# Two passes of VectorE that write a layer norm finished into x, in place of a normalized copy that is scaled at the split

### Which function is being tuned?

```python
def layernorm(x, g, b):
    mu = x.mean(-1, keepdims=True)
    var = jnp.square(x - mu).mean(-1, keepdims=True)
    return (x - mu) * lax.rsqrt(var + LN_EPS) * g + b

for i in range(DEPTH):          # DEPTH = 2
    x = layernorm(DN_ALPHA * x + 0.5 * swiglu(x, ffn_w13[i, 0], ffn_w2[i, 0]), ln_g[i, 0], ln_b[i, 0])   # ln0_i
    y = hybrid_mixer(x, ...)
    x = layernorm(DN_ALPHA * x + y, ln_g[i, 1], ln_b[i, 1])                                               # ln1_i
    x = layernorm(DN_ALPHA * x + 0.5 * swiglu(x, ffn_w13[i, 1], ffn_w2[i, 1]), ln_g[i, 2], ln_b[i, 2])    # ln2_i
```

### Which lines change?

The final norm and the layer norms but the last are written by what was `norm_out`, now `norm_natural`: for a layer norm one pass forms (x - mean) * gain into `xn` (it needs no root), a second one xn * root + bias into `x`, each in two halves of 512 columns; the final norm is one pass. The transposes read `x`. The leading part is then a plain copy and the remainder one subtraction. `natural`, its waits and its semaphore are gone. Each half signals `xn_ready`, four times a norm, and the transposes of each two groups wait for their half.

```diff
-XN = 3
+XN = 4
-            tsplit("final", *gain_of("final"))
+            tsplit("final")
-                tsplit(f"ln0_{i}", *gain_of(f"ln0_{i}"))
+                tsplit(f"ln0_{i}")
...
-            def natural(name, part):
-
-                step_no, t = divmod(part, TT)
-                if part == 0:
-                    dve.wait_ge(sem("gain_in"), 32 * (naturals[name] + 1))
-                if step_no == 0:
-                    ins = V_.tensor_tensor(x[:, t, :], xn[:, t, :], gb[:, 0, :], ALU.mult)
-                else:
-                    ins = V_.tensor_tensor(x[:, t, :], x[:, t, :], gb[:, 1, :], ALU.add)
...
-            def norm_out(name, t):
+            def norm_natural(name, t, ready):
 
                 dve.wait_ge(sem("gain_in"), 32 * (naturals[name] + 1))
                 halves = (slice(0, PN), slice(PN, D))
+                if name == "final":
+                    dve.wait_ge(sem("root_ready"), TT * norms[name] + t + 1)
+                    for c in halves:
+                        V_.scalar_tensor_tensor(x[:, t, c], x[:, t, c], nrm[:, 3, t:t + 1], gb[:, 0, c], ALU.mult, ALU.mult).then_inc(sem(ready), 1)
+                    return
                 for c in halves:
                     step(V_.scalar_tensor_tensor(xn[:, t, c], x[:, t, c], mv[:, t, 0:1], gb[:, 0, c], ALU.subtract, ALU.mult))
                 dve.wait_ge(sem("root_ready"), TT * norms[name] + t + 1)
                 for n, c in enumerate(halves):
                     step.settle(1 - n)
-                    V_.scalar_tensor_tensor(x[:, t, c], xn[:, t, c], nrm[:, 3, t:t + 1], gb[:, 1, c], ALU.mult, ALU.add).then_inc(sem("out_ready"), 1)
+                    V_.scalar_tensor_tensor(x[:, t, c], xn[:, t, c], nrm[:, 3, t:t + 1], gb[:, 1, c], ALU.mult, ALU.add).then_inc(sem(ready), 1)
...
-                    if bias is not None:
-                        for k in range(2):
-                            kk = 2 * g + k
-                            step(V_.tensor_scalar(hbuf[:, n % 2, k], leading[:, k], bias[:, kk:kk + 1], None, ALU.subtract))
-                        leading = hbuf[:, n % 2]
...
-                    if nat is not None and j in (2, 4, 6, 8)[:2 if nat == "final" else 4]:
-                        natural(nat, j // 2 - 1)
...
+                src = x if name in naturals else xn
                 for t in range(TT):
-                    pe.wait_ge(sem("xn_ready"), XN * norms[name] + t + 1)
                     for g in range(4):
-                        if t and g == 2:
-                            pe.wait_ge(sem("xn_ready"), XN * norms[name] + XN)
+                        if g % 2 == 0:
+                            pe.wait_ge(sem("xn_ready"), XN * norms[name] + 2 * t + g // 2 + 1)
                         for k in range(2):
-                            ins = nc.tensor.transpose(trp[g][:, (2 * k + t) * P:(2 * k + t + 1) * P], xn[:, t, (2 * g + k) * P:(2 * g + k + 1) * P], ident)
+                            ins = nc.tensor.transpose(trp[g][:, (2 * k + t) * P:(2 * k + t + 1) * P], src[:, t, (2 * g + k) * P:(2 * g + k + 1) * P], ident)
```

More of the change, by code:

```diff
@@ L685, in next_gain @@
                 n = naturals[name]
-                pool.wait_ge(sem("xnat_ready"), n + 1)
+                pool.wait_ge(sem("xn_ready"), XN * (norms[name] + 1))
                 load_gain(order[n + 1])
@@ L1068, in squares @@
                     if n < 2:
-                        act.wait_ge(sem("xnat_ready"), naturals[f"ln0_{i}"] + 1)
+                        act.wait_ge(sem("xn_ready"), XN * (norms[f"ln0_{i}"] + 1))
                     else:
@@ L1218, in _ @@
                 gemm(f"wo{i}", lambda j, u: None)
-                tsplit(f"ln1_{i}", *gain_of(f"ln1_{i}"))
+                tsplit(f"ln1_{i}")
                 ffn(3 + 2 * i)
                 if i < DEPTH - 1:
-                    tsplit(f"ln2_{i}", *gain_of(f"ln2_{i}"))
+                    tsplit(f"ln2_{i}")
         @block.vector
@@ L1278, in moments, with norm @@
                     V_.scalar_tensor_tensor(nrm[:, 0, one], nrm[:, 2, one], eps, mv[:, t, 1:2], ALU.add, ALU.add).then_inc(sem("var_ready"), 1)
-            def norm(name, center=False, ts=range(TT)):
+            def norm(name, ts=range(TT)):
                 for t in ts:
@@ L1284, in norm @@
                     for c in (slice(0, D),) if t == 0 else (slice(0, PN), slice(PN, D)):
-                        if center:
-                            ins = V_.tensor_scalar(xn[:, t, c], x[:, t, c], mv[:, t, 0:1], nrm[:, 3, t:t + 1], ALU.subtract, ALU.mult)
-                        else:
-                            ins = V_.tensor_scalar(xn[:, t, c], x[:, t, c], nrm[:, 3, t:t + 1], None, ALU.mult)
-                        ins.then_inc(sem("xn_ready"), 1)
-            def natural(name, part):
-                step_no, t = divmod(part, TT)
-                if part == 0:
-                    dve.wait_ge(sem("gain_in"), 32 * (naturals[name] + 1))
-                if step_no == 0:
-                    ins = V_.tensor_tensor(x[:, t, :], xn[:, t, :], gb[:, 0, :], ALU.mult)
-                else:
-                    ins = V_.tensor_tensor(x[:, t, :], x[:, t, :], gb[:, 1, :], ALU.add)
[L1300 to L1303, removed]
-            def norm_out(name, t):
+                        ins = V_.tensor_scalar(xn[:, t, c], x[:, t, c], nrm[:, 3, t:t + 1], None, ALU.mult)
+                        ins.then_inc(sem("xn_ready"), 1 if t else 2)
+            def norm_natural(name, t, ready):
                 dve.wait_ge(sem("gain_in"), 32 * (naturals[name] + 1))
                 halves = (slice(0, PN), slice(PN, D))
+                if name == "final":
[3 more added lines that the diff above has]
+                    return
                 for c in halves:
@@ L1313, in norm_out, with tsplit @@
                     step.settle(1 - n)
-                    V_.scalar_tensor_tensor(x[:, t, c], xn[:, t, c], nrm[:, 3, t:t + 1], gb[:, 1, c], ALU.mult, ALU.add).then_inc(sem("out_ready"), 1)
-            def tsplit(name, gain=None, bias=None, groups=range(4), to=xT):
+                    V_.scalar_tensor_tensor(x[:, t, c], xn[:, t, c], nrm[:, 3, t:t + 1], gb[:, 1, c], ALU.mult, ALU.add).then_inc(sem(ready), 1)
+            def tsplit(name, gain=None, groups=range(4), to=xT):
                 to_hi, to_lo = to[:, :, 0, :], to[:, :, 1, :]
@@ L1327, in tsplit, with add_to_x @@
                     leading = to_hi[:, ks, :].bitcast(F32)
-                    if bias is not None:
-                        for k in range(2):
-                            kk = 2 * g + k
-                            step(V_.tensor_scalar(hbuf[:, n % 2, k], leading[:, k], bias[:, kk:kk + 1], None, ALU.subtract))
-                        leading = hbuf[:, n % 2]
                     for k in range(2):
                         kk = 2 * g + k
-                        if bias is not None:
-                            step.settle(1 - k)
                         V_.scalar_tensor_tensor(to_lo[:, kk, :], tr[:, k], gain[:, kk:kk + 1], leading[:, k],
                                                 ALU.mult, ALU.subtract).then_inc(sem("xlo_ready"), 1)
-            def add_to_x(name, to, eps, center=False, scale=None, nat=None):
+            def add_to_x(name, to, eps, center=False, scale=None):
                 def add(u, j, ts):
@@ L1349, in evacuate @@
                         wait_filled(dve, u)
-                        if nat is not None:
-                            dve.wait_ge(sem("xnat_ready"), naturals[nat] + 1)
                         add(u, j, slice(0, TT)).then_inc(*freed(u))
@@ L1360, in evacuate @@
                     moments(0, eps, center)
[L1361 to L1364, removed]
+                    normed(0)
                     wait_filled(dve, u)
@@ L1369, in evacuate, with normed, ffn @@
                     moments(1, eps, center)
-                    if to:
-                        norm(to, center, range(1, TT))
+                    normed(1)
+                def normed(t):
+                    if to is None:
+                        norm_natural(f"ln2_{DEPTH - 1}", t, "out_ready")
+                    elif to in naturals:
+                        norm_natural(to, t, "xn_ready")
                     else:
-                        norm_out(f"ln2_{DEPTH - 1}", 1)
+                        norm(to, range(t, t + 1))
                 return evacuate
             def turned(name, to=xT):
-                tsplit(name, *gain_of(name), groups=range(2), to=to)
+                gain = None if name in naturals else gain_of(name)[0]
+                tsplit(name, gain, groups=range(2), to=to)
                 split_lo(late.pop(0))
-                tsplit(name, *gain_of(name), groups=range(2, 4), to=to)
+                tsplit(name, gain, groups=range(2, 4), to=to)
                 late_splits()
-            def ffn(f, to, eps, center=False, scale=None, nat=None):
+            def ffn(f, to, eps, center=False, scale=None):
                 def gate(j, u):
@@ L1420, in hidden @@
```

(14 more changed lines are left out.)

### What does the profiler show before the change?

The page is one execution under the profiler, slowest core; times in us unless marked ns, Lnnn a source line. Parts: engine busy times, 40 slices in busy tenths (PEclk is TensorE's granted clock), DMA queues, the critical chain, the costliest instruction groups (busy, mean ns, idle before and its releaser), DMA issues.

```text
span 2105.1 us, 33893 instructions
## 1 busy us (share of the span) xinstructions
PE 2056.6 (98%) x14656; PEld 1803.1 (86%) x14656; DVE 1438.6 (68%) x1674; ACT 1057.7 (50%) x1257; POOL 87.1 (4%) x101
## 2 busy tenths in 40 slices
PE   8899999999999999999989999999999999999998
PEld 7878888989888898997778889888889977788887
DVE  8967766567765664876667676467569576677764
ACT  5545644655644553556544455355435564444542
POOL 1000000000000000220000000000003200000000
PEclk9999999999999999999999999999999999999999
DMA  8155655436655655563302466556646533135663
GB/s 194 14 190 178 187 200 170 147 114 186 192 192 171 218 184 192 174 223 123 127 29 101 158 206 210 189 172 197 205 159 210 191 124 116 43 120 162 198 210 130
DMA packets 259701, 342.44 MB, mean 163 GB/s; under 512 B 23373, under 2 KB 169382, under 8 KB 259552
## 3 DMA queue, kind: packets, MB, share of 16 engines
q1 hardware_dynamic: 253984, 328.90, 48.9%
q0 software_dynamic: 2896, 9.15, 1.4%
q10 hardware_dynamic: 2672, 2.22, 0.6%
HBM read 338.14 MB, written 2.10 MB: 162 GB/s over the span
## 4 chain that ended last, share of the span: by engine, by line
PE 89%; DVE 7%; ACT 2%; issue 1%; DMA 1%; POOL 0%; SPq 0%; DVEq 0%; ACTq 0%
PE trp L2165 16%; PE acc L2165 13%; PE acc L1993 12%; PE acc L1995 12%; PE acc L1994 12%; PE acc L2009 4%; PE trp L1993 2%; PE trp L1995 2%; PE trp L1994 2%; PE acc L2016 2%; PE acc L2058 1%; PE acc L2247 1%; PE acc L2631 1%; PE acc L2626 1%; PE trp L2631 1%
## 5 line engine op out<-in xcount | busy, mean ns | idle before, releaser
L1240 DVE TENSOR_TENSOR w_lo<-raw,w_hi 128x2048 fp32r<-128x2048 f32 (+1 forms) x312 | 704.7, 2260 | 376.2 <-ACT w_hi L742 374.6
L742 ACT ACTIVATE w_hi<-raw 128x2048 fp32r<-128x2048 f32 (+1 forms) x312 | 586.1, 1879 | 500.2 <-PE acc L1995 192.7
L2165 PE MATMUL trp<-xT,w_hi 128*128 128x512 f32 x960 | 228.3, 390 | 0.0
L2165 PEld LDWEIGHTS trp<-xT,w_hi 128*128 128x128 f32 x960 | 177.9, 188 | 35.5
L1993 PE MATMUL acc<-w_hi,hT_hi 128*128 128x512 f32 x528 | 205.5, 389 | 0.0
L1994 PE MATMUL acc<-w_lo,hT_hi 128*128 128x512 f32 x528 | 205.5, 389 | 0.0
L1995 PE MATMUL acc<-w_hi,hT_lo 128*128 128x512 f32 x528 | 205.4, 389 | 0.0
L1993 PE MATMUL acc<-xT,w_hi 128*128 128x256 f32 x704 | 199.6, 283 | 0.0
L1994 PE MATMUL acc<-xT,w_hi 128*128 128x256 f32 x704 | 199.2, 283 | 0.0
L1995 PE MATMUL acc<-xT,w_lo 128*128 128x256 f32 x704 | 199.2, 283 | 0.0
L2165 PE MATMUL acc<-xT,w_hi 128*128 128x512 f32 x768 | 182.5, 390 | 0.0
(11 more groups left out here) (444 smaller groups left out, 3377.2 us busy)
## 6 DMA issues: line engine op xcount, KB each, us to landing
raw<-in_ffn_w SPq DMA_DIRECT2D x184, 512.0 KB
raw<-in_w_in SPq DMA_DIRECT2D x60, 1024.0 KB
raw<-in_ffn_w_up SPq DMA_DIRECT2D x88, 512.0 KB
raw<-in_ffn_w SPq DMA_DIRECT2D x40, 1024.0 KB
raw<-in_ffn_w_down SPq DMA_DIRECT2D x20, 1024.0 KB
raw<-in_ssm_w_glu SPq DMA_DIRECT2D x16, 512.0 KB
raw<-in_kv_w SPq DMA_DIRECT2D x8, 1024.0 KB
raw<-in_w_branch_a SPq DMA_DIRECT2D x8, 1024.0 KB
```

Of the source, the lines that this page charges most:

```text
L742: A(w_hi[:, p % SPL, 0:kt, :], raw[:, p % RAW, 0:kt, :], ACT.Copy).then_inc(hi_ready, 1)
L1240: V_.tensor_tensor(w_lo[:, p % SPL, 0:kt, :], raw[:, p % RAW, 0:kt, :], w_hi[:, p % SPL, 0:kt, :].bitcast(F32), ALU.subtract).then_inc(lo_ ...
L2165: ins = mm(places(out[n // 2][:, n % 2]), weights[:, p % SPL, k, n * P:n * P + P], tokens_of(k0 + k), start=first and k == 0, stop=last an ...
```

### How fast was the old version?

| what | before |
|---|---|
| time, median of 3 runs | 2105.34 us (2103.53 to 2106.28) |
| profiled execution: span (a time of its own is not listed beside the three) | 2105.1 us |
| TensorE busy | 2056.6 us (98%) |
| VectorE busy | 1438.6 us (68%) |
| ScalarE busy | 1057.7 us (50%) |
| `natural`, the multiply (12 times) and the add (10 times) | 15.7 and 13.8 us |
| split of the remainder with a bias: 40 subtractions, 40 fused | 12.2 and 17.4 us |

### Faster or slower?

Change in run time: +0.4%.

The changed kernel took 2113.8 us (median of 5 runs, 2112.06 to 2117.28), the kernel before 2106.28 us beside it (5 runs, 2103.53 to 2108.03). The ratio is 1.004, with a 95% interval of [1.0029, 1.0051]: slower by some 8 us, and clear of noise. The profiled execution took 2112.62 us, with a span of 2110.8 us.

A forecast was written before the change was run, and what follows sets the result against it. TensorE was taken to bound the kernel, with change only at six norms: about 1.4 us at each of five layer norms (7 us), 0.5 us at the final norm, less 0.5 us given back, forecasting 2112.3 us, between 2108.5 and 2115.5.

The forecast's parts named there:

- TensorE bounds the kernel: Whole kernel: TensorE is busy for 98% of the span, and none of its listed waits is for a weight remainder.
- VectorE's time inside a product is worth almost nothing: Middle of a product: removing the passes that scale and shift x by whole rows should buy almost nothing.
- The half microsecond that the prediction gave back: Outside the norms: 0.5 us taken off the forecast time for VectorE time freed elsewhere.
- the second tokens' chain grows by 1.0 us: Five layer norms between products: add to last normalized rows takes 4.49 us for 3.51, so the product starts 1.0 us later.
- the first tokens' two passes hold VectorE for 0.45 us more: Five layer norms: from the first tokens' add to the next add 4.41 us, before 3.95 with 0.60 idle; 0.45 us more.
- The final norm was put at 0.5 us: Final norm, where one pass replaces one pass: 0.5 us longer.
- the cheaper split behind the transposes gains nothing: Splits after the transposes: no gain, since TensorE already runs through those products without a gap.
- The strongest counter case: Mixers: ScalarE and VectorE run ahead, waits behind VectorE shrink by over 7 us, time about 2102 us; 0.07 for faster.

### Why was the prediction right?

The main cause of the result is the chain of VectorE at the norms between two products. There TensorE has nothing else to do, and two fused passes over each token tile (a pass is two instructions, each for 512 columns and with two tensors), of which the second has to finish, replace one pass. From the first idle moment of TensorE (its first warming product) to the first product behind the norm it took 4.50 us before and 5.70 to 6.03 us after the change at the five layer norms, and 4.55 and 5.22 us at the final norm: 7.37 us in all, of the some 8 us that the ratio of 1.004 stands for. In the profiled executions, from the first changed norm to the end, the changed one is 8.9 us longer: these 7.37, 1.49 us of a lower clock (below), and 0.14 us in the mixers. With the five layer norms written in one pass again (gain and bias left out, everything else of the change kept) the stretches were 4.66 us and the kernel took 2106.98 us beside 2105.17 us for the kernel before, a difference that is not clear of noise.

- That TensorE bounds the kernel, and that VectorE's time inside a product is worth almost nothing, held. VectorE was busy 21.6 us less, and a feed-forward chain between two norms took 183.01 us before and 183.02 us after. The half microsecond that the prediction gave back for it is not seen.
- That the second tokens' chain grows by 1.0 us, read from the last norm of the kernel before, which had the new form already: 0.86 us was measured (with the first tokens' rows alone put back to one pass the stretch took 5.36 us, for 4.50 before). The estimate compared the ends of the second half of the rows (0.98 us) and took the rest as equal; but at the first layer norm the old form came from there to the product in 0.79 us (845.71 to 846.50), since TensorE was still busy with the first four transposes, and the new one in 0.67 us (844.60 to 845.27), since the first four run during the second half of the pass.
- That the first tokens' two passes hold VectorE for 0.45 us more: 0.46 us was measured at norms behind a feed-forward layer (the add of the second tokens came 0.66 us after the first warming product, before 0.20). Behind a mixer it varies between executions, from 0.14 to 0.68 us, with the end of VectorE's weight split ahead of it.
- The final norm was put at 0.5 us and measured 0.67. So the terms came to 7.5 us, and the traces have 7.37. The forecast itself lay 7.0 us above the kernel before, by the half microsecond given back.
- That the cheaper split behind the transposes gains nothing held; with one pass restored and the plain split kept, the first product even came 0.09 us later behind the last transposes.
- The strongest counter case, that the mixers' waits shrink by more than 7 us, did not come: their stretches were 342.30 and 341.76 us before and 341.31 and 342.89 us after. (Against the sum of 7.5 us, its 2102 us would have taken some 10 us.)

One term was not in the sum: the clock. The text ahead of the prediction says that only idle time and waits can move the end; the clock moves it through the busy time itself. In each of two traces of the changed kernel TensorE came out of one of the five waits, of 1.8 us, and ran its first products at a lower granted clock (0.62 of full in 4.5 us of one, so for most of it at the lower level of 1.2 GHz), and they took 1.5 us longer; the kernel before, which waited 0.56 us there, has no such norm. When TensorE was kept at work through these waits by two more warming products, the time went from 2112.67 to 2110.6 us on the same chip, with the next products nearly as late as ever. The Trainium skill, "TensorE: Matmul & The Clock Gate", Part 1, says that the clock follows how busy the engine has been; the trace agrees in that the clock was 0.62 after one such wait and 1.00 at all six norms when the waits were filled, but after the other four waits it was 1.00 too. The runs of the two kernels overlap by 0.8 us and their intervals overlap, so that the 2 us are the clock's is likely and not shown; the half-clock products themselves are. The chain is 7.4 us without it. That the forecast of 2112.3 us came within 1.5 us of the median is in part luck: this term is as large, and so is what one execution loses or wins at other waits (the kernel before lost 1.6 us at the lower clock near its start in its trace, the changed kernel nothing at that place).

Why one pass of the old form is so much shorter than two of the new is seen in the instructions: one subtraction and multiplication (tensor_scalar) over 128x512 takes 0.54 us, over 128x1024 0.81 us, and a fused instruction over 128x512 takes 0.74 us, four of them to a token tile. The Trainium skill, "VectorE: DVE Perf Modes", section "The perf-mode tier table", has float32 tensor_scalar in SBUF at twice the rate of tensor_tensor; it has no row for the fused instruction. The durations agree in direction: the row passes of the kernel before, multiplications of two tensors of 128x1024, took 1.31 us where tensor_scalar took 0.81. The chain does not pay the whole difference, since the first fused pass runs while GpSimd forms the root, for which VectorE waited 0.67 us before.

### What carries over to other kernels?

Where one engine is busy nearly all the time, look for the few places where it has run dry, and count what the change puts between the last result and the next product there; work that was taken from another engine elsewhere (21.6 us of VectorE here) was worth nothing that the stretches show. Passes that can be fused into steps already on the way (gain and bias in the activation that rounds, the natural rows made later) belong off that chain, even if they are then done twice and cost more in all. A longer wait also has to be priced for the clock that the engine comes out with; filling it with products that nobody reads kept the clock up in both traces here and does not shorten the wait.

### What did the runs show of the hardware?

A wait of 1.8 us between two groups of eight transposes, with TensorE busy before it, was followed by the lower clock in two traces, each time at one layer norm of five and not the same one; the products behind it came 0.85 us apart by fours in place of 0.48 and lost 1.5 us. The other four waits of each trace, 1.59 to 2.00 us long, were followed by the full clock, so the length of the wait alone does not decide it.

GpSimd's power of one column (128x1) took 0.98 to 1.01 us at each layer norm where a fused pass of VectorE over two tensors in SBUF ran beside it, and 0.55 to 0.57 us where VectorE stood waiting for the root. With one pass put back for the first or the second tokens alone, the short time went with those tokens at all five norms. Spans on GpSimd are rough in these profiles, and the cause was not tested apart from this.
